# Feed-forward banks emptied by ScalarE alone, with gating on GpSimd and the threshold moved by VectorE

### Which function is being tuned?

```python
def post_norm(x, out, gate, weight, g, b):
    return layer_norm(ALPHA * x + weight * gate[:, None, :] * out, g, b)

def swiglu(h, w_gate, w_up, w_down):
    a = jnp.einsum('btd,df->btf', h, w_gate)
    u = jnp.einsum('btd,df->btf', h, w_up)
    return jnp.einsum('btf,fd->btd', jax.nn.silu(a) * u, w_down)
...
    s = jnp.einsum('bqhd,bsd->bqhs', iq.astype(F32), ik.astype(F32)) * (IDX_DH ** -0.5)
    index_score = jnp.einsum('bqh,bqhs->bqs', iw.astype(F32), jax.nn.relu(s))
    index_score = jnp.where(admissible[None], index_score, NEG)
    _, idx = lax.top_k(index_score, topk)
    logits = jnp.where(valid[:, :, None, :], logits, NEG)
    p = jax.nn.softmax(logits, axis=-1)
...
    x = post_norm(x, jnp.einsum('btm,md->btd', mixed, w_out), 1.0 + gt2, 1.0, ln2_g, ln2_b)
    x = post_norm(x, swiglu(modulate(x, sh3, sc3), f2_gate, f2_up, f2_down), 1.0 + gt3, 0.5, ln3_g, ln3_b)
```

### Which lines change?

Every feed-forward, down-projection and output-projection result in a bank `G` is now copied by ScalarE into one of two SBUF buffers `GE`, and the bank is free after that; the copies of the transposed mask go to ScalarE too. GpSimd forms the gated products from `GE` in three operations for each step (before: two on VectorE), and VectorE adds the projections from `GE` later. For up to 1024 keys VectorE counts all of them, for more it counts two thirds and ScalarE one third; VectorE moves the threshold itself. The feed-forward weights lie in three slots of one chunk (before: two of two chunks), the down projection is made in quarters of 256 columns, feed-forward steps are dealt out evenly over the rounds, two of them beside the transposes of the mask, and the transposed queries are loaded a round ahead. The layer norms of GpSimd are split over several steps.

```diff
...
-            WGU = [sb(es, "WGU%d" % i, [128, 2, 8, 256], BF16) for i in range(2)]
-            WB = WGU[0][:].rearrange("p a b n -> p (a b n)")
+            WGU = sb(es, "WGU", [128, 3, 2, 8, 128], BF16)
...
-            S = sb(es, "S", [128, 256])
+            S = [sb(es, "S%d" % i, [128, 256]) for i in range(2)]
...
+            GE = [sb(es, "GE%d" % i, [128, 512]) for i in range(2)]
...
+            def first_keys(nk):
+
+                return nk if nk <= 1024 else nk - nk // 3 // 64 * 64
+
+            def split(t):
+                return t >= 2 and first_keys(keys_of(t)) < keys_of(t)
...
             def g_free(u):
                 if u.g >= 2:
                     pe.wait_ge(s[gsb[u.g % 2]], u.g // 2)
-
-            def t_free(u):
-                if u.t_last:
-                    dve.wait_ge(s[u.t_last[0]], u.t_last[1])
+                if u.g - 2 in u.gk:
+                    pe.wait_ge(s["th"], u.gk[u.g - 2])
+
+            def e_done(e, n):
+
+                e.wait_ge(s[gef[n % 2]], n // 2 + 1)
...
                     for it in range(NIT):
                         dve.wait_ge(s["thr"], th0[p] + it) if th0[p] + it else None
-                        dve.tensor_scalar(out=M[:, 0:n1], in0=x[:, 0:n1], scalar1=BS[:, 3:4], scalar2=0.5 * (nk - n1) - TOPK + 0.5,
-                                          op0=ALU.is_gt, op1=ALU.add, accum_out=BS[:, 4:5]).then_inc(s["bq"], 1)
-                        yield
-                        yield
+                        if split(t):
+                            dve.tensor_scalar(out=M[:, 0:n1], in0=x[:, 0:n1], scalar1=BS[:, 3:4], scalar2=TOPK - 0.5 - n1 - 0.5 * (nk - n1),
+                                              op0=ALU.is_le, op1=ALU.add, accum_out=BS[:, 4:5]).then_inc(s["bq"], 1)
+                            dve.tensor_tensor(out=BS[:, 7:8], in0=BS[:, 3:4], in1=HK[:, it + 1:it + 2], op=ALU.subtract).then_inc(s["bq"], 1)
+                            yield
+                            dve.wait_ge(s["bq"], q + 2)
+                            dve.wait_ge(s["sg"], sg0[p] + it + 1)
+                            dve.scalar_tensor_tensor(out=BS[:, 6:7], in0=BS[:, 5:6], scalar=-0.5, in1=BS[:, 4:5],
+                                                     op0=ALU.mult, op1=ALU.is_gt).then_inc(s["bq"], 1)
+                            dve.wait_ge(s["bq"], q + 3)
+                            dve.tensor_scalar(out=BS[:, 3:4], in0=BS[:, 6:7], scalar1=HK[:, it:it + 1], scalar2=BS[:, 7:8],
+                                              op0=ALU.mult, op1=ALU.add).then_inc(s["thr"], 1)
+                            q += 3
+                        else:
+                            dve.tensor_scalar(out=M[:, 0:nk], in0=x[:, 0:nk], scalar1=BS[:, 3:4], scalar2=0.5 - TOPK,
+                                              op0=ALU.is_gt, op1=ALU.add, accum_out=BS[:, 4:5]).then_inc(s["bq"], 1)
+                            yield
+                            dve.wait_ge(s["bq"], q + 1)
+                            dve.tensor_scalar(out=BS[:, 6:7], in0=BS[:, 4:5], scalar1=0.0, scalar2=HK[:, it:it + 1],
+                                              op0=ALU.is_gt, op1=ALU.mult).then_inc(s["bq"], 1)
+                            dve.wait_ge(s["bq"], q + 2)
+                            dve.tensor_scalar(out=BS[:, 3:4], in0=BS[:, 6:7], scalar1=BS[:, 3:4], scalar2=HK[:, it + 1:it + 2],
+                                              op0=ALU.add, op1=ALU.subtract).then_inc(s["thr"], 1)
+                            q += 2
...
-                        act.wait_ge(s["sg"], sg0 + 2 * it + 1)
-                        act.wait_ge(s["bq"], b + 6 + it)
-                        act.activation(out=BS[:, 6:7], in_=BS[:, 5:6], func=AF.Sign, scale=-0.5, bias=BS[:, 4:5]).then_inc(s["sg"], 1)
-                        act.wait_ge(s["sg"], sg0 + 2 * it + 2)
-                        act.activation(out=BS[:, 3:4], in_=BS[:, 6:7], func=AF.Identity, scale=HK[:, it + 1:it + 2],
-                                       bias=BS[:, 3:4]).then_inc(s["thr"], 1)
+                elif t >= 2:
+                    for _ in range(NIT + 1):
...
+                    h = len(units) // 2
+                    if step == h + 3 and h >= 2:
+                        values(m0 + h, *units[h])
+                    if 2 <= step < len(units) + 2 and (step != h + 2 or h < 2):
...
-                    if j0 % 8:
-                        u.g += 1
-                    else:
-                        g_act(u, MT[:, j0:j0 + nb, :] if nb > 1 else MT[:, j0, :], nb)
+                    g_act(u, MT[:, j0:j0 + nb, :] if nb > 1 else MT[:, j0, :], nb)
...
+            def s2_sp(p, u):
+                units = steps_of(SEQ[p])
+                for step in range(len(units) + 3):
+                    if step < len(units):
+                        u.m += 1
+                        u.w += 1
+                    if step == len(units) + 1:
+                        u.s2_w[p] = u.w
+                        if p + 1 < NT:
+                            load_q(p + 1, u)
...
-            def weight(r):
-                k = [keys_of(SEQ[p]) if 0 <= p < NT else 0 for p in (r, r - 1, r - 2)]
-                return 7.0 * k[0] + 3.2 * k[1] + (19000 if k[1] > 256 else 0) + 7.6 * k[2] + 3000
 
             FSTEPS, done = [], 0
             for r in range(NT + 3):
                 if most_steps(r):
-                    n = round((ends[-1] - done) * weight(r) / sum(weight(x) for x in range(r, NT + 4)))
-                    n = min(n, most_steps(r) - done)
+                    n = min(round((ends[-1] - done) / (NT + 4.2 - r)), most_steps(r) - done)
...
-                        slot = (fw // 2) % 2
-                        if c % 2 == 0:
-                            pe.wait_ge(s[fws[slot]], W0[slot] + 16 * (fw // 4 + 1))
+                        slot = fw % 3
+                        pe.wait_ge(s[fws[slot]], W0[slot] + 16 * (fw // 3 + 1))
...
-                                i = pe.matmul(G[u.g % 2][:, :], lhsT=H[:, c, li * 128:(li + 1) * 128], rhs=WD[:, c, half * 512:(half + 1) * 512],
+                                i = pe.matmul(G[u.g % 2][:, 0:256], lhsT=H[:, c, li * 128:(li + 1) * 128], rhs=WD[:, c, q4 * 256:(q4 + 1) * 256],
...
             def late_act(u):
                 if u.late:
-                    j, c, n, nt = u.late
+                    kind, n, e, w = u.late
                     u.late = None
+                    g, o = G[n % 2], GE[e % 2]
                     act.wait_ge(s["gg_ps"], n + 1)
-                    if j + c:
-                        g_done(act, u.gu[(j, c - 1) if c else (j - 1, NFC - 1)] - 1)
-                    act.activation(out=S[:, 0:nt], in_=G[n % 2][:, 0:nt], func=AF.Tanh, scale=0.5).then_inc(s["th"], 1)
-
-            def late_dve(u):
-                if u.late and u.late[0] == "down":
-                    q, half, n = u.late[1:]
+                    if kind == "copy":
+                        if e >= 2:
+                            e_done(act, e - 2)
+                        act.copy(out=o[:, 0:w], in_=g[:, 0:w]).then_inc(s[gsb[n % 2]], 1)
+                    else:
+                        k = kind
+                        if k >= 2:
+                            act.wait_ge(s["fs"], 2 * (k - 1))
+                        act.activation(out=S[k % 2][:, 0:w], in_=g[:, 0:w], func=AF.Tanh, scale=0.5).then_inc(s["th"], 1)
+                        if e >= 2:
+                            e_done(act, e - 2)
+                        act.copy(out=o[:].rearrange("p (a n) -> p a n", a=2)[:, :, 0:w],
+                                 in_=g[:].rearrange("p (a n) -> p a n", a=2)[:, :, 0:w]).then_inc(s[gsb[n % 2]], 1)
+
+
+            def late_dve(u, upto):
+                while u.late2 and u.late2[0][-1] <= upto:
+                    kind, q, part, kd, n, e = u.late2.pop(0)
+                    w = 512 if kind == "rb" else 256
+                    hs = slice(part * w, (part + 1) * w)
+                    g_done(dve, n)
+                    if kind == "ff" and kd == 1:
+                        dve.wait_ge(s["gbl"], 16)
+                    dve.tensor_tensor(out=GE[e % 2][:, 0:w], in0=GE[e % 2][:, 0:w], in1=GB[:, kd, hs], op=ALU.mult).then_inc(s["ge_m"], 1)
+                    u.gm += 1
+                    dve.wait_ge(s["ge_m"], u.gm)
+                    if kind == "rb":
+                        x = XR
+                        if part == 0:
+                            dve.wait_ge(s[xrl[q % 2]], 16 * (q // 2 + 1))
+                    else:
+                        x = XF[q % 2]
+                        if part == 0:
+                            dve.wait_ge(s[xfl[q % 2]], X0[q % 2] + 16 * (q // 2 + 1))
+                    dve.scalar_tensor_tensor(out=x[:, hs], in0=x[:, hs], scalar=ALPHA, in1=GE[e % 2][:, 0:w],
+                                             op0=ALU.mult, op1=ALU.add).then_inc(s[gef[e % 2]], 1)
+
+
+            def late_pool(u):
+                if u.late:
+                    j, c, n, e, w = u.late
                     u.late = None
```

(99 more changed lines are left out.)

234 lines of the change are left out of this document (132 added, 102 removed).

### What did one profiled run look like?

The page is one execution under the profiler, slowest core; times in us unless marked ns, Lnnn a source line. Parts: engine busy times, 40 slices in busy tenths (PEclk is TensorE's granted clock), DMA queues, the critical chain, the costliest instruction groups (busy, mean ns, idle before and its releaser), DMA issues.

```text
span 2789.5 us, 44940 instructions; the slowest of 8 cores (2758.3 to 2789.5 us)
## 1 busy us (share of the span) xinstructions
PE 1908.0 (68%) x14679; PEld 1122.6 (40%) x14679; DVE 1186.5 (43%) x2304; ACT 1126.9 (40%) x2600; POOL 733.3 (26%) x716
## 2 busy tenths in 40 slices
PE   0155999989728979942445556877777777777784
PEld 0132646545314534520233224454444444535453
DVE  0000242231404545514353645557665666566432
ACT  0030131231123535425564674554756565564210
POOL 0001141241424645540323121123131302122321
PEclk9997999999958989956656577999988988879897
DMA  8959727638094776191677219353332342415254
GB/s 196 163 87 143 91 53 99 84 69 106 38 175 99 132 133 127 56 133 16 65 75 86 41 42 245 109 196 128 113 133 106 108 154 78 174 46 194 93 180 159
DMA packets 270787, 315.73 MB, mean 113 GB/s; under 512 B 97931, under 2 KB 214493, under 8 KB 257890
## 3 DMA queue, kind: packets, MB, share of 16 engines
q0 software_dynamic: 204496, 106.20, 31.1%
q1 hardware_dynamic: 66066, 206.67, 21.8%
HBM read 369.53 MB, written 61.02 MB: 154 GB/s over the span
## 4 chain that ended last, share of the span: by engine, by line
PE 43%; DMA 17%; issue 14%; DVE 9%; ACT 8%; POOL 7%; SPq 0%; DVEq 0%; ACTq 0%; POOLq 0%
PE p_G L2026 7%; DMA s_WGU<-fgs_scratch 6%; PE p_Gr L622 6%; PE p_pY L414 5%; PE p_pA L396 5%; PE p_pB L400 5%; PE p_G L2044 4%; DVE s_M L1357 4%; DMA s_WC<-w_cond 3%; DMA s_WU<-f1u 2%; PE p_G L1811 2%; DMA s_qT<-qts_scratch 2%; DMA s_X<-xin 2%; PE p_IA L1235 1%; ACT s_E L1508 1%
## 5 line engine op out<-in xcount | busy, mean ns | idle before, releaser
L2026 PE MATMUL p_G<-s_xmT,s_WGU 128*128 128x256 bf16 (+1 forms) x3168 | 409.1, 293 | 136.7 <-DMA s_WGU<-fgs_scratch 78.0
L2026 PEld LDWEIGHTS p_G<-s_xmT,s_WGU 128*128 128x128 bf16 x3168 | 318.5, 108 | 214.8 <-issue 157.9
L1357 DVE TENSOR_SCALAR_CACHE_REDUCE s_M<-s_I,s_BS 128x1568 bf16<-128x1568 f32 (+14 forms) x270 | 329.6, 1221 | 167.2 <-ACT s_BS L1392 133.5
L396 PE MATMUL p_pA<-s_xmT,s_WG 128*128 128x512 bf16 (+2 forms) x1056 | 191.0, 325 | 49.5 <-DMA s_WU<-f1u 36.4
L464 DVE TENSOR_TENSOR s_H<-s_S,p_pB 128x512 bf16<-128x512 f32 (+2 forms) x132 | 70.1, 532 | 336.6 <-PE p_pB L400 334.6
L1280 ACT ACTIVATE s_R<-p_W 128x1024 bf16<-128x1024 f32 (+4 forms) x180 | 158.4, 888 | 88.7 <-PE p_W L1250 64.6
L445 ACT ACTIVATE s_S<-p_pA 128x512 f32<-128x512 f32 (+2 forms) x132 | 62.4, 473 | 307.4 <-PE p_pA L396 307.4
L400 PE MATMUL p_pB<-s_xmT,s_WU 128*128 128x512 bf16 (+2 forms) x1056 | 185.8, 319 | 0.0
L2085 DVE SCALAR_TENSOR_TENSOR s_S<-s_S,p_G 128x256 f32<-128x256 f32 (+1 forms) x198 | 80.2, 405 | 247.7 <-ACT s_S L2061 247.0
L2061 ACT ACTIVATE s_S<-p_G 128x256 f32<-128x256 f32 (+1 forms) x198 | 72.8, 368 | 256.0 <-PE p_G L2026 232.3
L1508 ACT ACTIVATE s_E<-p_W 128x1024 bf16<-128x1024 f32 (+1 forms) x144 | 139.4, 972 | 91.0 <-PE p_W L1459 90.4
(11 more groups left out here) (221 smaller groups left out, 3198.6 us busy)
## 6 DMA issues: line engine op xcount, KB each, us to landing
s_WGU<-fgs_scratch SPq DMA_DIRECT2D x99, 1024.0 KB, 5.6
s_WC<-w_cond POOLq DMA_DIRECT2D x9, 2048.0 KB, 24.2
s_WG<-f1g POOLq DMA_DIRECT2D x33, 512.0 KB, 5.9
s_WU<-f1u POOLq DMA_DIRECT2D x33, 512.0 KB, 7.8
s_X<-xin SPq DMA_DIRECT2D x17, 512.0 KB, 13.3
xs_scratch<-s_X SPq DMA_DIRECT2D x17, 512.0 KB, 2.6
s_Xm<-xs_scratch SPq DMA_DIRECT2D x17, 512.0 KB, 4.5
s_XR<-xs_scratch SPq DMA_DIRECT2D x17, 512.0 KB, 4.9
```

The lines of the kernel that those rows point to most:

```text
L396: i = pe.matmul(a[:, 0:sn], lhsT=WG[slot][:, kc, cc * 128:(cc + 1) * 128], rhs=xmT[:, kc, s0:s0 + sn], start=(kc == 0), stop=(kc == 7))
L1357: dve.tensor_scalar(out=M[:, 0:n1], in0=x[:, 0:n1], scalar1=BS[:, 3:4], scalar2=0.5 * (nk - n1) - TOPK + 0.5, op0=ALU.is_gt, op1=ALU.add, ...
L2026: i = pe.matmul(G[u.g % 2][:, 256 * part:256 * part + nt].rearrange("p (l n) -> p l n", n=128), lhsT=WGU[slot][:, part, kc, (c % 2) * 128: ...
```

### How fast was the old version?

| | before |
|---|---|
| median of 3 runs | 2784.39 us (2779.79 to 2795.05) |
| profiled execution: its time; the traced span of the slowest core | 2791.22; 2789.5 us |
| busy PE / DVE / ACT / POOL, whole span | 1908.0 / 1186.5 / 1126.9 / 733.3 us |
| busy in 2100 to 2300 us, PE / DVE / ACT / POOL | 146.95 / 126.37 / 123.66 / 33.58 us |
| busy in 1500 to 1700 us, PE / DVE / ACT / POOL | 94.13 / 92.58 / 111.90 / 47.40 us |
| granted TensorE clock in those two stretches | 0.88; 0.62 |
| busy in 2700 to 2790 us, PE / DVE / ACT / POOL | 52.55 / 26.56 / 6.12 / 21.04 us |

### Did it help?

Slower: a run takes 1.0% more time than it did.

| | before | after |
|---|---|---|
| median | 2786.34 us (5 runs) | 2819.4 us (5 runs) |
| ratio to before, 95% interval | | 1.0105 [1.007, 1.014] |
| profiled execution: its time; span of the slowest core | 2791.22; 2789.5 us | 2807.56; 2805.9 us |
| busy PE / DVE / ACT / POOL, whole span | 1908.0 / 1186.5 / 1126.9 / 733.3 us | 1912.6 / 1251.9 / 1062.1 / 1179.0 us |

The kernel became about 1% slower. In some executions the cores of one die show a lower granted clock and the time is longer; the ratios and the times given singly leave these out, and each median given lies within 3 us of the one without them.

A forecast was written before the change was run, and what follows sets the result against it. No engine was taken as full; waits on PE and the threshold loop's length were to count. Gains of 70 + 50 + 10 less 30 made 100 us, giving 2685 us, range 2585 to 2785.

The forecast's parts named there:

- banks, weights and queries: Three PE waits, 49.0, 27.6 and 22.6 us; ScalarE frees, three weight slots and earlier query loads give back about 70 us.
- a bank freed by ScalarE is freed sooner: Feed-forward banks: frees by ScalarE, instead of VectorE after its products, were to help cut PE's 49.0 us bank wait.
- The threshold loop: VectorE counts 1408 keys, not 1536, and moves the threshold in 0.3 us: 135 us over 270 passes, counted as 50.
- Even steps and the tail: Feed-forward steps dealt more evenly, and the tail where weight loads show: perhaps 10 us gained.
- The quarters and the copies: Down projection in quarters doubles its weight loads, ScalarE copies every bank; with GpSimd's in-order products, 30 us taken back.
- GpSimd holding the copied values: GpSimd, waiting in order, stalls ScalarE then PE some 8 us in each of 14 rounds: near 2815 us; slower overall 0.12.

### Why was the prediction wrong?

The forecast was 2685 us, about 100 us faster; the kernel took 2819.4 us, 1.0105 [1.007, 1.014] of before. Of the 134 us between the two, about 20 are a cost that the forecast did not have, and the rest is in the main gains that did not come.

**The main cause of the slowdown was a part of the change that the forecast had left out of its sum.** The second feed-forward's weights are converted and laid out during the input projection by transfers that GpSimd issues. The change made 44 of 128 columns out of 22 of 256, and the forecast put this at nothing. The input projection then ends 18 us later (1195 against 1177 us, mean of eight cores), and the whole core stage starts that much later. With 22 wide transfers put back, each filling one whole block, the kernel took 2797.87 us, 1.0022 [0.9994, 1.005] of before: about 20 of the some 30 us of slowdown are this. (That kernel is for its time alone: its second feed-forward reads other columns than its own, of the same sizes.)

The transfers show it directly: for the gate weights 22 of 256 KB took 6.3 us each where 11 of 512 KB took 7.8. Rows of 128 bf16 columns are 256 bytes, and the profile's count of packets under 512 B rose from 97931 to 144923. By the page "DMA: Bandwidth & Descriptors" of the Trainium skill, section Specifications, transfers below 512 B miss the line rate; the trace agrees in direction. But what holds the projection up is GpSimd's issuing: its instructions for these loads doubled, from 10.6 + 9.6 to 20.2 + 19.0 us busy, and in the chain that ended last from 850 to 1180 us they hold 16.3 us, where they held 2.2 before and again 2.2 with the wide transfers (means of eight cores). GpSimd is also idle longer before some of them (46.0 us in all, before 26.1), and the profile does not say what it waits for there. A run with as many transfers of another width was not made, so how much the narrow rows themselves cost stays open.

**The expected gain of the core stage did not come: from its first threshold count to the end it took 1506 us, before 1502.** By the terms of the forecast's sum:

- *PE waited 99.2 us for banks, weights and queries, and about 70 were to be given back.* From 1750 to 2650 us the wait for weights fell from 27.6 to 18.8 us and the queries (22.6 us) left the list, but the wait for the banks of the feed-forward steps rose from 49.0 to 67.1 us: about 13 us were given back. The step that failed is "a bank freed by ScalarE is freed sooner". Most banks were: from a step's last matmul to the freed bank the median fell from 3.0 to 2.3 us. But one step in ten took 6.9 us or more, before 6.0 (all steps between 1700 and 2540 us on eight cores), and PE waits for the late ones. ScalarE's first operation on the bank, the tanh of the gate, began 6.0 us or more after the matmuls in one step of ten, before 3.8: it stands in order behind ScalarE's other work, and waits for a free buffer in turn (36.8 us in all for GpSimd's products). Waits that the forecast did not list moved as well. Those for the mask (38.1 us) and for the attention's output (36.9 us) all but went, 23.6 us of waiting for GpSimd's layer norm (before 5.5) and 14.6 for a load of the output projection's input came up, and over all waits of PE's matmuls, mean of eight cores, 227 us became 214. It is not GpSimd's slowness alone: with the gated products on VectorE the wait for banks was 69.0 us on a core where it was 63.7 with GpSimd.
- *The threshold loop was to be 0.5 us shorter a pass, worth 50 us in all.* The three one-column operations that move the threshold were put at 0.3 us; they took 0.306 + 0.343 + 0.273 = 0.92 us. Two of them read two tensors, and ended with the GpSimd operation that they met (shown below). Written with one tensor input they took 24 us out of the whole (2773.76 against 2797.87 us, both with the wide transfers). The loop did get shorter: from first count to mask, summed over the 15 tiles of the slowest core, 913 us instead of 1105. But a tile's loop is mixed with other work of the round, and from the first feed-forward step to the last mask the rounds shrank by only 32 us (886 to 854), with 11 chunk steps less in them. The sum also left out VectorE's load: VectorE lost 115 us of gated products and got 158 us of threshold operations, and was busy 620 us of 840 where it had been 541 (core 7, 1700 to 2540 us).
- *Even steps and the tail were to give 10 us.* The even dealing is worth more than that in the new order: the new kernel with wide transfers and the one-tensor threshold took 2773.76 us, and 2819.28 with the steps dealt by the old rule. But it leaves 11 more of the 198 chunk steps (one column chunk of one block each) after the last selection mask; at the 61 us of 22 steps that the eighth block took before, these are some 30 us, an estimate, and they are most of the 40 us by which the end grew (212 to 252). So most of the 32 us won in the rounds was work put off. The eighth block itself grew from 61 to 72 us, with GpSimd's products in its chain; with the products on VectorE it took 64.
- *The quarters and the copies were to cost 30 us.* No run measured them apart. The matmuls of the down projection took 131.3 us where they took 119.5 for as many columns (core 0, 1700 to 2540 us).
- *GpSimd holding the copied values was the strongest way to slower, near 2815 us.* That this figure lies near the measured 2819.4 is chance: its own terms (130 us of gains less 112, and 30 lost) add up to 2797 us. The products took 0.76 to 0.78 us each, put at 0.6, and ScalarE's tanh waited 36.8 us for them, not 112. Taking the products off GpSimd made the kernel slower still, 2838.37 us, and VectorE's busy time rose from 620.67 to 673.67 us in 840. So the products on GpSimd were not the loss.

What stays open: with the preparation and the threshold changed the kernel is 0.9924 of before, but with other columns than its own; wide transfers that keep the order beside loads of whole one-chunk blocks were not tried. Even dealing (some 45 us in that kernel) and GpSimd's products (some 20 in the kernel after) are gains in the new order. If they add up, the rest of the change, the copies, the quarters of the down projection and the new positions among it, must cost some 45 us; this is worked out and not measured.

### What carries over to other kernels?

Follow every array whose layout a change touches back to the place that writes it: a finer slot in one stage can mean more and narrower transfers in another stage, and there their issuing can lie on the path. When steps are dealt differently over rounds, count how many are left at the end before shorter rounds are taken for a gain. When work moves off an engine, count what moves onto it at the same time. And before work moves to GpSimd, look at what VectorE runs beside it: a short operation with two tensor inputs can often be written with one and a per-partition scalar.

### What did the runs show of the hardware?

A one-column VectorE operation with two tensor inputs that begins while GpSimd works on two tensors of many columns ends with that GpSimd operation. VectorE in the kernel after (start us, us, what):

```profile
2221.98 2.30 DVE L1374 TENSOR_TENSOR s_BS<-s_BS,s_HK 128x1 f32<-128x1 f32 x1
...
2224.72 0.27 DVE L1381 TENSOR_SCALAR s_BS<-s_BS,s_HK 128x1 f32<-128x1 f32 x1
...
2226.25 1.94 DVE L1374 TENSOR_TENSOR s_BS<-s_BS,s_HK 128x1 f32<-128x1 f32 x1
```

and GpSimd at that time:

```profile
2221.92 2.34 POOL L2238 TENSOR_TENSOR s_XF<-s_XF,s_LNG 128x1024 f32<-128x1024 f32 x1
...
2224.69 1.19 POOL L1933 TENSOR_SCALAR s_XR<-s_XR,s_mv 128x1024 f32<-128x1024 f32 x1 [0.18 <-POOL s_mv L1930]
2225.84 2.34 POOL L2238 TENSOR_TENSOR s_XF<-s_XF,s_LNB 128x1024 f32<-128x1024 f32 x1
```

The first subtraction ends at 2224.28 us, GpSimd's product at 2224.26; the second at 2228.19 and 2228.18. The `TENSOR_SCALAR` at 2224.72, with GpSimd at work, takes its usual 0.27 us. In the rounds without feed-forward steps (1300 to 1560 us) the same subtraction takes 154 ns, from 1750 us on 362. The page "SBUF — State Buffer" of the Trainium skill, section Who interferes with whom, says that VectorE's second SBUF input comes through a read interface that it shares with GpSimd, and that such contention is an exclusive lock. The trace agrees: 2.30 us beside a GpSimd product, 154 ns without.

This is no single case. Of the 2592 threshold operations with two tensor inputs on the eight cores, the 1554 that met no GpSimd operation took 141 to 161 ns. Of the 588 that began with more than 0.3 us left of a GpSimd `TENSOR_TENSOR` of 128 columns or more, 552 ended within 0.06 us of its end. Beside GpSimd operations of one column they took 151 to 171 ns in the mean. The two operations written with one tensor input and a per-partition scalar took 216 ns at most in the 622 cases that lay wholly beside a GpSimd `TENSOR_TENSOR`.

Loading a step's 512 KB as one half of each 8 KB row, instead of one whole block, landed in 4.8 us instead of 4.3 to 4.4, though the rows of 4 KB are the same. With half blocks:

```profile
s_WGU<-fgs_scratch SPq DMA_DIRECT2D x198, 512.0 KB, 4.8
```

and with whole blocks and the same wide preparation:

```profile
s_WGU<-fgs_scratch SPq DMA_DIRECT2D x198, 512.0 KB, 4.4
```

The two kernels differ only in this layout, and the one with half blocks took 2815.36 us against 2797.87: that is most of what the wide preparation gains.
